# Residual by tokens, 512-column products, row norms and one order for the down chunks

**Profiler page.** How to read it: one execution, slowest core, us unless ns; L and a number is a source line. 1 busy time by engine, 2 the same in 40 slices (tenths; PEclk the granted TensorE clock), 3 DMA queues, 4 the chain that set the end, 5 groups by cost and what they waited for, 6 DMA issues and landing times.

```text
span 1001.6 us, 16032 instructions
## 1 busy us (share of the span) xinstructions
PE 964.0 (96%) x6491; PEld 875.2 (87%) x6495; DVE 801.5 (80%) x1094; ACT 528.3 (53%) x655; POOL 22.8 (2%) x19
## 2 busy tenths in 40 slices
PE   6999969999999999999999999999999999999998
PEld 6999848899999999989999988988889998888886
DVE  6897984798888888799989878888975758765555
ACT  4887264554444556545444446556566464445452
POOL 1000000200000000000000000000000110000000
PEclk9999989999999999999999999999999999999999
DMA  8853321577776757479898865544433558755551
GB/s 246 250 167 126 122 84 48 174 254 272 230 264 227 270 193 252 127 261 336 290 374 284 299 223 126 185 153 126 127 127 119 169 176 281 242 190 191 186 168 42
DMA packets 146779, 199.86 MB, mean 200 GB/s; under 512 B 13232, under 2 KB 123818, under 8 KB 146730
## 3 DMA queue, kind: packets, MB, share of 16 engines
q1 hardware_dynamic: 146730, 199.20, 59.4%
HBM read 198.13 MB, written 1.05 MB: 199 GB/s over the span
## 4 chain that ended last, share of the span: by engine, by line
PE 68%; DVE 19%; ACT 4%; issue 4%; SPq 2%; DMA 1%; POOL 0%; DVEq 0%; ACTq 0%
PE psX L1819 21%; PE psX L1784 12%; DVE wlo L970 4%; PE psA L1784 4%; PE psA L1780 4%; PE psA L1779 4%; PE psX L1789 2%; PE psX L1791 2%; PE psX L1790 2%; PE psA L1796 2%; PE psA L1797 2%; PE psA L1798 2%; ACT whi L487 2%; PE psX L1847 2%; PE psX L1857 2%
## 5 line engine op out<-in xcount | busy, mean ns | idle before, releaser
L970 DVE TENSOR_TENSOR wlo<-raw,whi 128x2048 fp32r<-128x2048 f32 x151 | 345.5, 2289 | 74.6 <-ACT whi L487 74.2
L487 ACT CAST whi<-raw 128x2048 fp32r<-128x2048 f32 x150 | 286.1, 1911 | 112.1 <-PE psA L1784 64.4
L1819 PE MATMUL psX<-hboth,whi 128*128 128x512 f32 x960 | 229.1, 391 | 0.6 <-DVE scr L1376 0.6
L1819 PEld LDWEIGHTS psX<-hboth,whi 128*128 128x128 f32 x960 | 177.1, 188 | 35.6 <-DVE scr L1376 0.8
L1784 PEld LDWEIGHTS psX<-hboth,wlo 128*128 128x128 f32 x1200 | 153.0, 191 | 4.7
L1784 PE MATMUL psX<-hboth,wlo 128*128 128x256 f32 x1200 | 155.7, 283 | 0.0
L732 ACT COPY scr<-psX 128x512 f32<-128x512 f32 x60 | 35.2, 586 | 147.5 <-PE psX L1784 147.5
L1779 PE MATMUL psA<-oh,whi 128*128 128x256 f32 x320 | 77.7, 283 | 0.0
L1780 PE MATMUL psA<-ol,whi 128*128 128x256 f32 x320 | 77.7, 283 | 0.0
L1779 PEld LDWEIGHTS psA<-oh,whi 128*128 128x128 f32 x320 | 61.4, 192 | 0.0
L1780 PEld LDWEIGHTS psA<-ol,whi 128*128 128x128 f32 x320 | 61.4, 192 | 0.0
(11 more groups left out here) (378 smaller groups left out, 1745.5 us busy)
## 6 DMA issues: line engine op xcount, KB each, us to landing
raw<-in_ffn_w SPq DMA_DIRECT2D x66, 1024.0 KB, 5.4
scr<-in_ada_w SPq DMA_DIRECT2D x36, 1024.0 KB, 7.6
raw<-in_w_in SPq DMA_DIRECT2D x33, 1024.0 KB, 5.7
raw<-in_w_ffn_gate SPq DMA_DIRECT2D x11, 1024.0 KB, 5.4
raw<-in_w_ffn_up SPq DMA_DIRECT2D x11, 1024.0 KB, 5.4
raw<-in_w_ffn_down SPq DMA_DIRECT2D x11, 1024.0 KB, 4.9
raw<-in_w_out SPq DMA_DIRECT2D x8, 1024.0 KB, 5.1
raw<-in_w_ple_gate SPq DMA_DIRECT2D x4, 1024.0 KB, 5.2
```

The source lines that it names most:

```text
L487: a_.copy(whi[b % 3][:, :], raw[b % 3][:, :]).then_inc(sem("hi_ready"), 1)
L970: v_.tensor_tensor(wlo[b % 3][:, :], raw[b % 3][:, :], whi[b % 3][:, :].bitcast(F32), ALU.subtract).then_inc(sem("lo_ready"), 1)
L1819: pe.matmul(psX[:, 2 * n + t, :], kview(whi[b % 3], KT)[:, k, P * t:P * t + P], hboth[:, k, :, :].rearrange("p x s -> p (x s)"), start=(k ...
```

**Starting point.**

| what | value |
|---|---|
| median of 3 runs | 1002.81 us (1002.65 to 1003.28) |
| the profiled execution's own time | 1003.38 us |
| its span | 1001.6 us |
| TensorE busy | 964.0 us (96%) |
| VectorE busy | 801.5 us (80%) |
| ScalarE busy | 528.3 us (53%) |
| GpSimd busy | 22.8 us (2%) |
| moved by DMA | 199.86 MB, mean 200 GB/s |
| chain that ended last, by engine | PE 68%, DVE 19%, ACT 4%, issue 4% |

**Task.**

```python
def rmsnorm(x, g, eps=EPS):
    xf = x.astype(jnp.float32)
    y = xf * lax.rsqrt(jnp.mean(xf * xf, axis=-1, keepdims=True) + eps)
    return (y * g.astype(jnp.float32)).astype(x.dtype)
...
        x = x + jnp.concatenate([o_da, o_hg], axis=-1) @ w_out[i]
        x = x + conv_glu(rmsnorm(x, norm_ffn_g[i]), w_ffn_gate[i], w_ffn_up[i],
                         ffn_conv_w[i], ffn_conv_b[i], w_ffn_down[i])
        gate = jax.nn.sigmoid(rmsnorm(x, norm_ple_g[i]) @ w_ple_gate[i])
        x = x + (p[i] @ w_ple[i]) * gate
    return rmsnorm(x, final_norm_g)
...
        h = modulate(x, norm_g[l, 0], mod[:, 0, 0], mod[:, 0, 1])
        x = x + 0.5 * mod[:, 0, 2][:, None, :] * swiglu(h, ffn1_w1[l], ffn1_w3[l], ffn1_w2[l])
        h = modulate(x, norm_g[l, 1], mod[:, 1, 0], mod[:, 1, 1])
        y = hybrid_mixer(h, w_in[l], fox_f_bias[l], fox_qk_g[l], dsa_qk_g[l], w_br_fox[l], w_br_dsa[l], w_out[l], rope_a, rope_i, top_k)
        x = x + mod[:, 1, 2][:, None, :] * y
        h = modulate(x, norm_g[l, 2], mod[:, 2, 0], mod[:, 2, 1])
        x = x + 0.5 * mod[:, 2, 2][:, None, :] * swiglu(h, ffn2_w1[l], ffn2_w3[l], ffn2_w2[l])
```

**Modification.** The residual is kept by tokens (`xr`, 128 tokens of each of 2 tiles by 1024 channels) through the whole kernel. The down chunks of FFN1 and FFN2, both output weights, the gate weight and the small weight beside it are products with 512 columns of weight as the moving operand. A norm's squares are summed along a row by ScalarE, its root is taken per token, VectorE scales the rows, TensorE turns them into channels, and ScalarE and VectorE apply gain and shift while they round to high and low parts. The gates of the second block go to DRAM and come back as a row on all partitions. All down chunks, with the last two of FFN3, are worked with both high products of all four groups first and the low product after; the accumulators are started by the first product instead of by a product with zeros.

```diff
-X_IN, X_OUT1, X_FFN1, X_PGATE, X_FINAL, X_FFN2, X_OUT2 = 0, 4, 9, 17, 22, 30, 38
-X_DOWN = [X_FFN1, X_FFN2]
+X_OUT1, X_FFN1, X_PGATE, X_FINAL, X_FFN2, X_OUT2 = 0, 4, 8, 12, 16, 20
+X_ROWS = {1: X_OUT1, 2: X_FFN1, 3: X_PGATE, 4: X_FFN2, 5: X_OUT2}
+HALVES = [(0, 0), (0, 1), (1, 0), (1, 1)]
...
+            def square(b, w, k, c):
+                return [(kview(raw[b % 3], 4), w.rearrange("(k p) n -> p k n", p=P)[:, 4 * k:4 * k + 4, 512 * c:512 * c + 512])]
+
             for j in range(4):
-                load(OUT1 + j, cols(OUT1 + j, A["w_out"][0], 256 * j))
+                load(OUT1 + j, square(OUT1 + j, A["w_out"][0], 1 - j // 2, j % 2))
...
+            for n, (at, ready) in enumerate(((16, (sem("gate_set"), 1)), (40, (sem("mod_set"), 3)), (64, (sem("gate_set"), 2)))):
+                pool.wait_ge(*ready)
+                pool.dma_start(gate_dram[n].rearrange("(k p) -> p k", p=P), modT[:, at:at + KT], allow_slow_non_contiguous=True).then_inc(sem("gate_kept"), 16)
+                pool.wait_ge(sem("gate_kept"), 16 * n + 16)
+                if n:
+                    pool.wait_ge(sem("x_ready"), (X_FFN2, X_OUT2)[n - 1] + 4)
+                pool.dma_start(grow[:, :], gate_dram[n].partition_broadcast(P)).then_inc(sem("gate_row"), 16)
...
+            def row_square(m, t, c):
+
+                act.wait_ge(sem("x_ready"), X_ROWS[m] + 2 * t + c + 1)
+                if m == 3 and t:
+                    act.wait_ge(sem("row_square"), 4 * 2 + c + 1)
+                a_.activation(ada_t[:, side(c)] if m == 3 else nbr[:, t, side(c)], xr[:, t, side(c)], ACT.Square,
+                              accum_out=st(sq_at + 2 * t + c)).then_inc(sem("row_square"), 1)
...
+            def row_root(m, t):
...
+                a_.activation(st(rl_at + t), st(sq_at + 2 * t + 1), ACT.Ln, bias=st(rb_at + t), scale=1.0 / D).then_inc(sem("row_log"), 1)
+                act.wait_ge(sem("row_log"), 2 * (m - 1) + t + 1)
+                a_.activation(st(rs_at + t), st(rl_at + t), ACT.Exp, scale=-0.5).then_inc(sem("row_root"), 1)
...
+            def row_hi(m, gain, shift):
+
+                for k in range(KT):
+                    act.wait_ge(sem("h_turned"), 4 * (m - 1) + k // 2 + 1)
+                    a_.activation(hh[:, k, :], h_of[m][:, k, :], ACT.Identity, bias=shift(k), scale=gain(k)).then_inc(sem("hhi_ready"), 1)
...
+            def x_update(x_at, n, bank, ready, gate=None):
+
+                t, c = HALVES[n]
+                dve.wait_ge(*ready)
+                x, y = xr[:, t, side(c)], nbr[:, t, side(c)]
+                if gate is None:
+                    v_.tensor_tensor(x, x, bank, ALU.add).then_inc(sem("x_ready"), 1)
+                    return
+                dve.wait_ge(sem("gate_row"), 16 * gate)
+                link(v_.tensor_tensor(y, bank, grow[:, side(c)], ALU.mult))
+                v_.tensor_tensor(x, x, y, ALU.add).then_inc(sem("x_ready"), 1)
...
+            def row_scale(m, t):
...
+                        v_.tensor_scalar(nbr[:, t, side(c)], xr[:, t, side(c)], st(rs_at + t), None, ALU.mult).then_inc(sem("h_scaled"), 1)
...
+                    modulation(4, psX[:, 0, :], 64, 72)
+                    half_gate(64)
...
+                for n in range(4):
+                    ready = (sem("rows_done"), 3 * f + n + 1) if n < 3 else (sem("wt_used"), b + 33)
+                    if f == 2:
+                        t, c = HALVES[n]
+                        dve.wait_ge(*ready)
+                        dve.wait_ge(sem("gate_row"), 48)
+                        link(v_.tensor_tensor(nbr[:, t, side(c)], psA[:, n, :], grow[:, side(c)], ALU.mult))
+                        v_.tensor_tensor(xr[:, t, side(c)], xr[:, t, side(c)], nbr[:, t, side(c)], ALU.add).then_inc(sem("out_ready"), 1)
+                    else:
+                        x_update((X_FFN1, X_FFN2)[f], n, psA[:, n, :], ready, (None, 1)[f])
...
+            def row_turn(m, t):
+
+                for k in range(KT):
+                    if k % 4 == 0:
+                        n = 2 * t + k // 4 + 1
+                        if m == 2:
+                            pe.wait_ge(sem("x_ready"), X_ROWS[m] + n)
+                        else:
+                            pe.wait_ge(sem("h_scaled"), 4 * (m - 1 - (m > 2)) + n)
+                    src = (xr if m == 2 else nbr2 if m == 3 else nbr)[:, t, P * k:P * k + P]
+                    ins = pe.transpose(h_of[m][:, k, tile_of(t)], src, ident)
+                    if t and k % 2:
+                        ins.then_inc(sem("h_turned"), 1)
...
-            def x_columns():
-
-                pe.wait_ge(sem("p_lo"), 1)
-                for k in range(KT):
-                    for t in range(TT):
-                        ins = pe.transpose(accv[:, k, P * t:P * t + P], xtok[:, t, P * k:P * k + P], ident)
-                    if k % 2:
...
+            def out1(ch, t, ks=range(4)):
+
+                half_k, c, b = 1 - ch // 2, ch % 2, OUT1 + ch
+                have(b)
                 for k in ks:
-                    ins = mm3(psW[:, j, 256 * t:256 * t + 256], (OUT1 + j, KT), lambda w: w[:, k, P * t:P * t + P],
-                              oh[:, k, :], ol[:, k, :], start and t == 0 and k == ks[0], stop and k == ks[-1])
+                    kk = 4 * half_k + k
+                    ins = mm3t(psX[:, 2 * c + t, :], (b, 4), lambda w: w[:, k, :], oh[:, kk, tile_of(t)], ol[:, kk, tile_of(t)],
+                               half_k == 1 and k == 0, half_k == 0 and k == 3)
...
+            def down_high(b, g, q, first):
+
+                t, c = HALVES[g]
+                for k in range(2):
+                    w = kview(whi[b % 3], 2)[:, k, side(c)]
+                    pe.matmul(psA[:, g, :], oh[:, q + k, tile_of(t)], w, start=(first and k == 0), stop=False, skip_group_check=True)
+                    pe.matmul(psA[:, g, :], ol[:, q + k, tile_of(t)], w, start=False, stop=False, skip_group_check=True)
+
+            def down_low(b, g, q, stop):
+
+                t, c = HALVES[g]
+                for k in range(2):
+                    ins = pe.matmul(psA[:, g, :], oh[:, q + k, tile_of(t)], kview(wlo[b % 3], 2)[:, k, side(c)], start=False,
+                                    stop=(stop and k == 1), skip_group_check=True)
+                return ins
+
+            def down(b, i, f, first):
+
+                have_hi(b, i)
+                pe.wait_ge(sem("flo_ready"), FSTEP * f + i + 1)
+                for g in range(4):
+                    down_high(b, g, 0, first)
+                have(b, i)
+                for g in range(4):
+                    ins = down_low(b, g, 0, False)
                 ins.then_inc(sem("wt_used"), 1)
...
-            def row_products(b, g, k, q, stop):
-
-                t, c = g // 2, 512 * (g % 2)
-                return mm3t(psA[:, g, :], (b, 2), lambda w: w[:, k, c:c + 512], oh[:, q + k, P * t:P * t + P],
-                            ol[:, q + k, P * t:P * t + P], False, stop)
-
-            def down(b, i, f, first):
-
-                if f == 2:
-                    have(b, i)
-                else:
-                    have_hi(b, i)
-                pe.wait_ge(sem("flo_ready"), FSTEP * f + i + first)
-                if f == 2:
-                    for g in range(4):
-                        for k in range(2):
-                            ins = row_products(b, g, k, 0, False)
-                    ins.then_inc(sem("wt_used"), 1)
-                    return
-                for o in range(KT):
-                    for k in range(2):
-                        high2(acc(o), b, 2, lambda w: w[:, k, P * o:P * o + P], oh[:, k, :], ol[:, k, :], False)
-                have(b, i)
-                for o in range(KT):
-                    for k in range(2):
-                        ins = low1(acc(o), b, 2, lambda w: w[:, k, P * o:P * o + P], oh[:, k, :], False)
+
+            def last_downs(b, f):
+
+                pe.wait_ge(sem("flo_ready"), FSTEP * f + FSTEP - 1)
+                have_hi(b + 31)
+                for g in range(4):
+                    down_high(b + 31, g, 0, False)
+                have(b + 31)
+                for g in range(4):
+                    ins = down_low(b + 31, g, 0, False)
                 ins.then_inc(sem("wt_used"), 1)
...
+                have_hi(b + 32)
+                pe.wait_ge(sem("flo_ready"), FSTEP * (f + 1))
+                for g in range(4):
+                    down_high(b + 32, g, 2, False)
+                have(b + 32)
+                for g in range(4):
+                    down_low(b + 32, g, 2, True).then_inc(sem("rows_done" if g < 3 else "wt_used"), 1)
+
...
-                for a in range(4):
-                    pe.matmul(psA[:, a, :], zeros[:, :], zeros[:, 0:1].broadcast_to([P, 512]), start=True, stop=False, skip_group_check=True)
...
+            def ffn(b, f, m):
+
+                gemm_pair(b, [FIRST[f][0][:, FIRST[f][1 + n], :] for n in range(2)], m)
...
+                gate_up(0)
...
+                down(b + 4, 0, f, True)
```

(197 more changed lines are left out.)

491 lines of the change are left out of this document (153 added, 338 removed).

**Outcome.** The edit cost 2.4% of the run time.

The changed kernel takes 1027.12 us (median of four runs, 1025.27 to 1030.72), the kernel before 1003.04 us beside it: a ratio of 1.0243, with a 95% interval of 1.0214 to 1.0272. It is 24 us slower. The profiled execution took 1026.69 us, its span is 1024.9 us.

A forecast was written before the change was run, and what follows sets the result against it. TensorE was taken to bound the kernel in the feed-forwards, with idle and filler at the five norms between. Terms -6.7 - 3 - 2 - 1.5 - 4 + 2 = -15.2 us, discounted for new waits: 990 us, range 983 to 999.

The forecast's parts named there:

- The gates through DRAM: Kernel end: last gate's row by two DRAM transfers, 7 us, less 1.73 us of saved products; eight DVE operations follow: plus 2 us.
- 22 down chunks, 6.7 us: First two feed-forwards: each down chunk goes from 5.76 us to about 5.46 with 512-column products; twenty-two give 6.7 us.
- The five norms, minus 4 us: Norms one to five: minus 1.5, plus 1.5, minus 2.5, 0, minus 1.5 us; mean products go, turns and serial steps come.
- the mean products: TensorE products at the norms, 10.4 us in the costliest line, 7.8 in two others; forecast to go, with five turns coming.
- 1.5 for the weights: Part of the output, gate and small weights' gain: 1.2 us per large one, 0.3 for the small; 3.9, counted as 3.
- 0.5 for zeroing: Part of the gain from dropping the zeroing products, forecast at about 1.5 us over the kernel.
- What the sum puts ahead of FFN1: Not itemised by stretch in the forecast; it includes minus 1.5 us at the first norm.
- The other side: Row norms each idle TensorE 4 us longer, gates' DRAM way 5 us longer; 25 us eat the gain: 1010 us; slower 0.09.

**Why the prediction was wrong.**

The forecast was 990 us, 13 us faster; the change is 24 us slower. The main cause is the way of the gate vectors through DRAM: without the scattered write and its wait (the row of gates then holds another vector), and with nothing else changed, the kernel's ratio to the one before falls from 1.0243 to 1.0111, which is 13.2 us. Two further losses of 5.9 and 7.8 us were not in the forecast at all; with all three undone, and filler products added in the norms (called all four edits below), the ratio is 0.996.

- **The gates through DRAM: the step that failed.** The prediction took 7 us for the two transfers, estimated from stores of 256 KB that land in 2.0 us, and charged 2 us in all. From the gate to the landing of its row it took 13.5 us (1003.49 to 1016.97): the 4 KB write, 8 times 4 bytes from each partition, is answered 8.6 us after its issue, and the broadcast takes 4.61. VectorE waited 13.58 us, and without the write the end of the kernel was 7.2 us shorter. The forecast also counted the last gate alone. The first gate's write fell into FFN2, where the loads of weights are densest: it took 13.4 us there, and the 1 MB loads beside it landed after 13 to 15 us instead of 7 to 9, and TensorE stood idle for 2.41 us and ran its next products at half clock; without the write that stage was 4.2 us shorter. The Trainium skill, "DMA: Bandwidth & Descriptors", section "Anatomy of one DMA — SWDGE (gpsimd) path", gives a transfer issued by GpSimd about 2.0 us and its bytes at 436 GB/s; by that the two would take 5.2 us, an estimate. The trace disagrees for a scattered write, with 8.6 us for the first alone.

- **22 down chunks, 6.7 us (22 times 0.30 is 6.6): right per product, lost to an address.** The forecast counted 24 products of 512 columns for 48 of 256 in each chunk. They do save: with the new buffers at the end of SBUF the stretch of FFN1 falls from 161.0 us before to 158.2. As changed it took 160.5, since every 512-column product of the program, also the wide ones that the change does not touch, took 0.233 us instead of 0.228. With those buffers moved, and nothing else, the kernel was 7.8 us faster. The diff shows the two new buffers ahead of the operands, but no row of the trace of before shown here tells that it matters.

- **An order that was not read.** At the end of FFN2 the change puts the fold of the modulation ahead of the last two down chunks; before, it stood inside the last one. TensorE works in order, so it waited 4.34 us for VectorE's reduction with a ready chunk behind it, and then ran some 12 products at half clock (0.63 us for a product of 0.39). With the fold behind the chunk before the last, the kernel was 5.9 us faster. The diff shows this move; the forecast did not read it, though the timeline of before had the reduction's end (596.4) later than the last wide product's (592.2).

- **The five norms, minus 4 us: the wrong sign.** The forecast took the mean products off TensorE and expected shorter norms. The products went, but the wait that they had filled grew: at the third norm, counted as 2.5 us shorter, 6.0 us lay between the last product of the gate weight and the first of FFN2 in the kernel before (410.25 to 416.26), and 10.7 as changed (404.18 to 414.83). Between FFN1's and FFN2's wide products the forecast's terms make minus 3 us (1.5 - 2.5 for the norms, 1.5 for the weights, 0.5 for zeroing); it became 3.8 longer, and still 3.3 longer with all four edits. From FFN2 to FFN3 they make minus 3.2 (1.5, 1.2 and 0.5); it became 10.1 longer as changed and is 1.9 longer with all four. Those two stretches hold 11 of the 13 us by which all four edits together stay short of the forecast's sum without its 2 us for the gates (17.2 us of gain forecast, 4 measured). What the sum puts ahead of FFN1 can't be read: that stretch differs by 4 us between runs. At the third norm the products begin 10.4 us after the last product ahead of them, even with fillers that keep the clock up: after the last residual come the squares, the two roots with some ten ScalarE operations on one value for each token of 0.2 to 0.3 us, the scaling, the turn and the rounding, in a row. That this list makes the norms longer was read from the timeline, and was not tried by shortening it; so this part of the loss is argued and not shown.

- **The clock.** The granted clock fell to 0.50 behind idle times of 6.41, 4.34 and 4.59 us, and behind the 2.41 us in FFN2, and what came behind them ran at 1.2 GHz: eight transposes took 1.97 us instead of 1.09. The kernel before had no such stretch between the first mixer and the end. The Trainium skill, "TensorE: Matmul & The Clock Gate", section "What's actually happening", says that half speed is the default and activity lifts it; the trace agrees, and filler products kept the clock at 1.00 through the third norm. They were worth 2.5 us, with an interval that holds zero: a companion of the idle time, not the main cause.

- **The other side was named, with too small a chance.** The prediction's strongest way to a slower kernel was norms that each leave TensorE idle 4 us longer and a way through DRAM 5 us longer, at 1010 us; its own 25 us on top of 990 make 1015. Both came, with two losses more, and the way through DRAM cost more in late loads and waits than the 5 us.

**What to carry to other kernels.**

Before a vector goes to DRAM and back, count its contiguous runs and what else the queues carry at that time: besides its own wait (7.2 us at the end here), a small scattered write can hold up large loads (4.2 us in FFN2). When an in-order engine gets a step moved forward, look up when its input is ready and put ready work ahead of it. When filler work is taken off a busy engine, ask what it was hiding: a norm that is cheaper in work can be longer as a chain.

**What the runs showed of the hardware.**

- The time of a product can depend on the address of its operands in SBUF. A shift of the operands `hboth`, `oh` and `ol` by 128 bytes in each partition takes 16 products of 512 columns from 3.63 to 3.73 us, and 16 of 256 columns from 1.91 to 1.90. In the wide products it is the moving operand (`hboth`) that moved. The down chunks' moving operand (`wlo`) lies ahead of the shift and kept its place, and eight of their products still went from 1.81 to 1.86 us; of their operands in SBUF only the stationary one moved. With the operands shifted by 4224 bytes (4096 and 128) the products were as slow as with 128 alone. Why 128 bytes matter was not tried.
- A write of 4 KB to DRAM in runs of 4 bytes, issued by GpSimd, landed after 8.3 to 13.4 us. In FFN2 the loads of the other queue beside it came almost to a stop: from about 400 to between 3 and 69 GB/s for the last third of a 13 us window. Whether the short runs or the issuing queue does it was not tried.
